# Expert rows placed, stored and fetched by DMA instead of by selection matmuls

### What does this kernel compute?

```python
def moe_swiglu(x, w_router, wg, wu, wd):
    logits = (x @ w_router).astype(F32)
    top_v, top_i = lax.top_k(logits, TOP_K)
    top_w = jax.nn.softmax(top_v, axis=-1)
    combine = jnp.einsum('blk,blke->ble', top_w, jax.nn.one_hot(top_i, N_EXPERTS, dtype=F32)).astype(x.dtype)
    y = jnp.zeros_like(x)
    for e in range(N_EXPERTS):
        y = y + combine[..., e:e + 1] * swiglu(x, wg[e], wu[e], wd[e])
    return y
...
for l in range(DEPTH):
    mix, new = mixer_block(rmsnorm(h, prm['g_mix'][l]), st, wl, lb_all[l])
    h = h + mix
    u = rmsnorm(h, prm['g_ffn'][l])
    if l % 2 == 0:
        h = h + swiglu(u, prm['w_ff_gate'][j], prm['w_ff_up'][j], prm['w_ff_down'][j])
    else:
        h = h + moe_swiglu(u, prm['w_router'][j], prm['w_ex_gate'][j], prm['w_ex_up'][j], prm['w_ex_down'][j])
    pg = jax.nn.sigmoid(rmsnorm(h, prm['g_ple'][l]) @ prm['w_ple_gate'][l])
    h = h + pg * (p[l] @ prm['w_ple'][l])
```

### What was edited?

The token rows (`utok`) are written by six indirect DMA transfers into a DRAM table `xrows`, each row at expert * 96 + rank; 96 rows are loaded per expert into `xtok` and transposed (`turn_in`), from expert 1 on. The rows `yg` of experts 0 to 6 are stored into `yrows`; in the last expert six indirect transfers fetch the two rows of each token, VectorE weighs and sums them (`weigh`), and 24 transposes (`turn_back`) bring them to the layout of `h`. The first expert still gathers by matmul, and the last one still scatters by matmul, after its `down`. The places are worked out on VectorE after the routing; parts of the tables are cleared in layer 0.

```diff
@@ -178,6 +178,13 @@
         lbt = sb("lbt", [128, 8, 2])
         lbv = sb("lbv", [128, DEPTH, 2, 2])
         ridx = sb("ridx", [128, 3, 8], U32)
+        place = sb("place", [128, 2, 3], U32)
+        plc = sb("plc", [128, 2, 3, 12])
+
+
+        ROWS = NE * CAP + 3 * 128
+        xrows = nc.dram_tensor("xrows", (ROWS, DM), F32, kind="Internal").ap()
+        yrows = nc.dram_tensor("yrows", (ROWS, DM), F32, kind="Internal").ap()
 
         at = [0]
...
+        sts2 = sts[:, :, :, :].rearrange("p q b n -> p (q b n)")
+        uf = u[:, :, :].rearrange("p k t -> p (k t)")
+        ychoice = ((sts2[:, 0:DM], sts2[:, DM:2 * DM], stm[:, :, :, :].rearrange("p q b t -> p (q b t)")),
+                   (uf[:, 0:DM], uf[:, DM:2 * DM], sth[:, :, :, :].rearrange("p q b t -> p (q b t)")))
+
         hid = mix[:, 0:FT * T].rearrange("p (f t) -> p f t", f=FT)
 
...
@@ -520,6 +539,16 @@
 
         @block.gpsimd
         def _(pool):
+            nc.gpsimd.memset(clear, 0.0).then_inc(clear_set, 1)
+
+            def clear_rows(rows, r0, r1):
+
+                n = (r1 - r0) * DM // 128
+                flat = rows[r0:r1].rearrange("r c -> (r c)").rearrange("(p f) -> p f", p=128)
+                for f in range(0, n, 1792):
+                    w = min(1792, n - f)
+                    pool.dma_start(flat[:, f:f + w], clear[:, 0:w]).then_inc(rows_clear, 16)
+
             for l in range(DEPTH):
                 if l:
...
+                    pool.wait_ge(clear_set, 1)
+                    clear_rows(xrows, CAP, NE * CAP)
+                    clear_rows(yrows, (NE - 1) * CAP, ROWS)
 
                 def store(dst, src):
...
@@ -570,6 +603,27 @@
                 pool.wait_ge(*ml_dve.at(l, "br"))
                 pool.dma_start(pt, pT[l]).then_inc(ple_in, 16)
             pool.wait_ge(out_sem, 16 * N_OUTS[0])
+            pool.wait_ge(rows_clear, 16 * N_CLEAR)
+            pool.wait_ge(*rt_dve.at(0, "place"))
+            pool.wait_ge(*rt_act.at(0, "utok2"))
+            for t, (t0, t1) in enumerate(TT):
+                for c in range(2):
+                    pool.indirect_dma_start(xrows[:, :], bass.IndirectOffsetOnAxis(place[0:t1 - t0, c, t:t + 1], 0),
+                                            utok[0:t1 - t0, t, :], None).then_inc(xrows_in, 16)
+            pool.wait_ge(xrows_in, 16 * 6)
+            pool.dma_start(xtok[0:CAP, :], xrows[CAP:2 * CAP]).then_inc(xtok_in, 16)
+            for e in range(NE - 1):
+                pool.wait_ge(main["yg"], e + 2)
+                pool.dma_start(yrows[e * CAP:(e + 1) * CAP], yg[0:CAP, :]).then_inc(yrow_out, 16)
+                if e < NE - 2:
+                    pool.wait_ge(main["xg_pe"], e + 3)
+                    pool.dma_start(xtok[0:CAP, :], xrows[(e + 2) * CAP:(e + 3) * CAP]).then_inc(xtok_in, 16)
+            pool.wait_ge(yrow_out, 16 * (NE - 1))
+            for t, (t0, t1) in enumerate(TT):
+                for c in range(2):
+                    pool.indirect_dma_start(ychoice[c][t][0:t1 - t0, :], None, yrows[:, :],
+                                            bass.IndirectOffsetOnAxis(place[0:t1 - t0, c, t:t + 1], 0)).then_inc(ychoice_in, 16)
+            pool.wait_ge(ychoice_in, 16 * 6)
 
         N_CONSTS = 16
...
@@ -1168,6 +1222,27 @@
                                         utok[:, t, k * 128:(k + 1) * 128], sel[:, t, :], start=(t == 0), stop=(t == 2))
                     last.then_inc(x["xg_pe"], 1)
 
+                def turn_in(e, bank):
+
+                    pe.wait_ge(xtok_in, 16 * e)
+                    for k in range(KT):
+                        last = nc.tensor.transpose((Q0, Q1)[bank][:, k // 4, (k % 4) * CAP:(k % 4 + 1) * CAP],
+                                                   xtok[0:CAP, k * 128:(k + 1) * 128], ID[0:CAP, 0:CAP])
+                    last.then_inc(main["xg_pe"], 1)
+
+                def turn_back(k):
+
+                    if k == 0:
+                        pe.wait_ge(main["yg"], NE)
+                    if k % 2 == 0:
+                        pe.wait_ge(mixed, k // 2 + 1)
+                    if k >= 2:
+                        pe.wait_ge(main["hadd"], KT + k - 1)
+                    for t, (t0, t1) in enumerate(TT):
+                        last = nc.tensor.transpose(Q2[:, k % 2, t0:t1], ychoice[0][t][0:t1 - t0, k * 128:(k + 1) * 128],
+                                                   ID[0:t1 - t0, 0:t1 - t0])
+                    last.then_inc(main["scat"], 1)
+
                 def ready(x, e, c0, i):
 
...
@@ -1202,7 +1277,10 @@
 
                 def down(x, e, c0, bank):
 
-                    pe.wait_ge(x["hadd"], e * KT + c0 * KT)
+                    if x is over:
+                        pe.wait_ge(x["hadd"], e * KT + c0 * KT)
+                    elif e == NE - 1:
+                        pe.wait_ge(x["hadd"], 2 * KT)
                     pe.wait_ge(x["hidt"], e * RND + (c0 * RND + RND - 1))
                     Y = [Q2[:, 0, 0:256], Q2[:, 1, 0:256], (Q0, Q1)[bank][:, 0, 0:256]]
...
@@ -1222,7 +1300,7 @@
                 def sel_turn(x, e, c0):
 
                     pe.wait_ge(x["selw"], e + (c0 + 1))
-                    pe.wait_ge(x["yg"], e + (c0 + 1))
+                    pe.wait_ge(x["yg"], NE + 1 if x is main else e + (c0 + 1))
                     for t, (t0, t1) in enumerate(TT):
                         last = nc.tensor.transpose(Q2[0:CAP, 0, t0:t1], selw[0:t1 - t0, t, :], ID[0:t1 - t0, 0:t1 - t0])
                     last.then_inc(x["selt_pe"], 1)
@@ -1230,7 +1308,7 @@
                 def scatter(x, e, c0, t):
 
                     if t == 0:
-                        pe.wait_ge(x["selt"], e + (c0 + 1))
+                        pe.wait_ge(x["selt"], 2 if x is main else e + (c0 + 1))
                     if t >= 2:
                         pe.wait_ge(x["hadd"], e * KT + (c0 * KT + t - 1))
                     mmul(Q2[:, t % 2, 0:T], yg[0:CAP, t * 128:(t + 1) * 128], selt[0:CAP, :], start=True, stop=True).then_inc(x["scat"], 1)
@@ -1259,20 +1337,18 @@
                             half_round(main, e, 1, r, 0, bank)
                             if r:
                                 hid_turn(main, e, 1, r - 1, 1 - bank)
-                            if e and r == 1:
-                                sel_turn(main, e - 1, 1)
-                            if e and r and r % 2 == 0:
-                                scatter(main, e - 1, 1, r - 2)
-                                scatter(main, e - 1, 1, r - 1)
+                            if e == NE - 1 and r >= RND - 4:
+                                turn_back(2 * (r - RND + 4))
+                                turn_back(2 * (r - RND + 4) + 1)
                             half_round(main, e, 1, r, 1, bank)
                         if e < NE - 1:
                             pe.wait_ge(main["hid"], e * RND + RND + RND - 1)
-                            gather(main, e + 1, 1, 1 - bank)
+                            turn_in(e + 1, 1 - bank)
                         hid_turn(main, e, 1, RND - 1, bank)
                         down(main, e, 1, bank)
-                    sel_turn(main, NE - 1, 1)
+                    sel_turn(main, 0, 1)
                     for t in range(KT):
-                        scatter(main, NE - 1, 1, t)
+                        scatter(main, 1, 1, t)
                     return over_flag
 
                 def expert_over(e, c0):
...
@@ -1700,6 +1776,8 @@
 
                 def take_y(x, e, c0, bank):
                     act.wait_ge(x["slab_done"], e * N_X + (c0 * N_X + N_X))
+                    if x is main and e:
+                        act.wait_ge(yrow_out, 16 * e)
                     Y = [Q2[:, 0, 0:256], Q2[:, 1, 0:256], (Q0, Q1)[bank][:, 0, 0:256]]
                     for q in range(3):
                         av(yg[TW * q:TW * q + TW, 768:1024], Y[q][3 * TW:, :], ACT.Copy)
@@ -1728,13 +1806,11 @@
                             silu(main, e, 1, r, bank)
                             if r:
                                 take_hid(main, e, 1, r - 1, 1 - bank)
-                            if e and r == 1:
-                                take_sel(main, e - 1, 1)
                         if e < NE - 1:
                             take_xg(main, e + 1, 1, 1 - bank)
                         take_hid(main, e, 1, RND - 1, bank)
                         take_y(main, e, 1, bank)
-                    take_sel(main, NE - 1, 1)
+                    take_sel(main, 0, 1)
                     return over_flag
 
...
@@ -2209,6 +2285,8 @@
                 dve.wait_ge(*hg_dve.at(l, "o"))
                 sample_state(hg_dve, hg_pe, sth, egc[:, :, NPB:]).then_inc(*hg_dve.did(l, "ss"))
                 dve.wait_ge(*hg_dve.at(l, "ss"))
+                if l == 0:
+                    dve.wait_ge(rows_clear, 16 * N_CLEAR)
                 norm_gate(hg_dve, hg_act, tt(6), tt(8), pr(l, "hnorm"), hgg, 1)
                 dve.wait_ge(*hg_dve.at(l, "br"))
 
...
@@ -2431,6 +2509,23 @@
                     dve.wait_ge(x["scat"], e * KT + (c0 * KT + t + 1))
```

(73 more changed lines are left out.)

### What does the profiler show before the change?

How to read it: one execution, slowest core, us unless ns; L and a number is a source line. 1 busy time by engine, 2 the same in 40 slices (tenths; PEclk the granted TensorE clock), 3 DMA queues, 4 the chain that set the end, 5 groups by cost and what they waited for, 6 DMA issues and landing times.

```text
span 2201.5 us, 53357 instructions
## 1 busy us (share of the span) xinstructions
PE 2126.1 (97%) x24524; PEld 1537.2 (70%) x24524; DVE 733.9 (33%) x1610; ACT 415.4 (19%) x871; POOL 25.3 (1%) x49
## 2 busy tenths in 40 slices
PE   6999999999999999999999999999999999999987
PEld 4766667768999976676677666766666566666655
DVE  4343454535766443543454421010101010000113
ACT  2411442111000023213522111011111011011112
POOL 0000000000000000000000000000000000000000
PEclk9999999999999999999999999999999999999999
DMA  6222222233334443122222328989898988989850
GB/s 246 96 78 79 87 88 80 92 124 131 135 134 151 138 148 126 68 80 88 96 71 98 115 96 317 393 308 387 320 365 338 353 343 341 354 322 382 318 224 24
DMA packets 64326, 425.68 MB, mean 193 GB/s; under 512 B 7648, under 2 KB 9952, under 8 KB 20192
## 3 DMA queue, kind: packets, MB, share of 16 engines
q1 hardware_dynamic: 59936, 408.58, 50.1%
q0 software_dynamic: 3472, 12.89, 1.5%
q10 hardware_dynamic: 688, 0.72, 0.1%
HBM read 414.58 MB, written 7.58 MB: 192 GB/s over the span
## 4 chain that ended last, share of the span: by engine, by line
PE 92%; DVE 4%; ACT 1%; issue 1%; DMA 1%; POOL 0%; DVEq 0%; SPq 0%; ACTq 0%
PE PJ L606 27%; PE Q L1190 17%; PE Q L1123 7%; PE Q L1218 6%; PE Q L1219 5%; PE PJ L1123 5%; PE Q L1191 4%; PE PJ L725 3%; PE Q L618 2%; PE Q L1167 2%; PE Q L1236 2%; PE Q L591 1%; PE Q L631 1%; PE Q L613 1%; PE PJ L1199 1%
## 5 line engine op out<-in xcount | busy, mean ns | idle before, releaser
L606 PE MATMUL PJ<-u,ring 128*128 128x320 f32 x2112 | 599.3, 438 | 11.4 <-ACT mix L1451 6.8
L606 PEld LDWEIGHTS PJ<-u,ring 128*128 128x128 f32 x2112 | 398.3, 191 | 184.0 <-issue 19.4
L1190 PE MATMUL Q<-ring,mix 128*32 128x256 f32 (+1 forms) x4224 | 289.9, 361 | 1.1 <-ACT mix L1676 0.9
L1191 PE MATMUL Q<-mix 128*32 128x256 f32 (+1 forms) x1344 | 281.0, 362 | 0.0
L1190 PEld LDWEIGHTS Q<-ring,mix 128*32 128x32 f32 x4224 | 170.2, 110 | 73.8 <-issue 9.2
L2428 DVE TENSOR_TENSOR mix<-mix,Q 128x256 f32<-128x256 f32 (+1 forms) x72 | 28.7, 399 | 576.4 <-PE Q L1191 351.1
L1191 PE MATMUL Q<-ring,mix 128*32 128x256 f32 (+1 forms) x960 | 197.7, 361 | 0.0
L1190 PE MATMUL Q<-mix 128*32 128x256 f32 (+1 forms) x2688 | 189.5, 363 | 0.0
L1191 PEld LDWEIGHTS Q<-mix 128*32 128x32 f32 x1344 | 142.9, 109 | 11.0
L1190 PEld LDWEIGHTS Q<-mix 128*32 128x32 f32 x2688 | 107.5, 109 | 59.6 <-issue 9.1
L1218 PE MATMUL Q<-mix 128*32 128x256 f32 x1728 | 129.7, 379 | 0.0
(11 more groups left out here) (459 smaller groups left out, 2773.5 us busy)
## 6 DMA issues: line engine op xcount, KB each, us to landing
ring<-in_slabs_dram SPq DMA_DIRECT2D x122, 1024.0 KB, 4.9
ring<-in_xslabs_dram SPq DMA_DIRECT2D x110, 1024.0 KB, 7.2
mix<-in_xslabs_dram SPq DMA_DIRECT2D x106, 1024.0 KB, 7.3
ring<-in_xslabs_dram SPq DMA_DIRECT2D x38, 768.0 KB, 5.6
mix<-in_xslabs_dram SPq DMA_DIRECT2D x26, 768.0 KB, 6.1
sts<-in_st_ssd_dram POOLq DMA_DIRECT2D x2, 1024.0 KB, 8.8
out_ssd_s_dram<-sts POOLq DMA_DIRECT2D x2, 1024.0 KB, 4.1
cst<-in_cst_dram SPq DMA_DIRECT2D x1, 1678.0 KB, 14.8
```

The costliest lines, as they stand in the source:

```text
L606: last = mmul(out, w[:, k - k0, j * 128:(j + 1) * 128], rhs[:, k, :], start=(start and k == k0), stop=(stop and k == k1 - 1))
L1190: mmul(out[TW * t:TW * t + TW, :], xg[:, k, TW * t:TW * t + TW], wa[:, k, :], start=(k == 0), stop=(k == KT - 1))
L1191: last = mmul(out[3 * TW:, :], xg[:, k, TW * a:TW * a + TW], wb[:, k, :], start=(k == 0), stop=(k == KT - 1))
```

### How long did it take before?

| | us |
|---|---|
| median of 3 runs | 2204.55 (2203.76 to 2207.89) |
| span of the profiled execution | 2201.5 |
| TensorE busy in the span | 2126.1 (97%) |
| VectorE busy | 733.9 (33%) |
| ScalarE busy | 415.4 (19%) |
| GpSimd busy | 25.3 (1%) |

### What was predicted before the run?

TensorE was taken to bound the expert stage: 75 us removed less 15 us of added transposes gives 60 us off 2204.5, ideally 2144.5 us. With about 6 us of waits it predicted 2150 us, range 2138 to 2174.

### Did it help?

Run time went down by 2.3%.

| | before | after |
|---|---|---|
| median, us (lowest to highest) | 2204.28 (2203.76 to 2207.89) | 2156.59 (2154.82 to 2158.55) |
| ratio, 95% interval | 1 | 0.9774 [0.9759, 0.9789] |
| span of the profiled execution, us | 2201.5 | 2156.5 |
| TensorE busy in the span, us | 2126.1 | 2072.0 |

The profiled execution after took the longest of its four (2158.55 us), and the runs of the kernel before, here and beside the experiments, differ by up to 7 us (2200.90 to 2207.89), so the two spans lie 45.0 us apart and the medians 47.7.

A forecast was written before the change was run, and what follows sets the result against it.

The forecast's parts named there:

- allowance for waits: Expert stage: TensorE waiting for weights and late result rows in the last expert take back together about 6 us.
- TensorE sets the pace and its work counts one for one: Expert stage, about 800 us: TensorE is always busy, so net 60 us taken off it shortens the kernel equally.
- two prices: TensorE in the expert stage: added transposes at 0.19 us each, 80 taking 15 us; seven removed returns worth 37 us.
- a margin of only 4 to 5 per cent: Weight stream per expert: about 385 GB/s needed against 403 seen when free; a few microseconds of TensorE waiting.
- some microseconds: Last expert: rows stored, fetched behind the weight stream and weighed on VectorE in time for the sixth round; size not given separately.
- The prediction's slower rival: Weight stream: if 347 GB/s is its limit, added rows cost 30 us, giving about 2235 us; chance of slower 0.05.
- Its count of the added rows: DMA row traffic: 13 x 0.4 MB per expert and 5.2 MB indirect, some 10.5 MB.

### Why was the prediction nearly right, and 6.6 us too low?

The main cause of the gain: gathers and returns by matmul left TensorE, the engine that sets the pace. With groups of eight transposes, 0.72 us each, in the place of gathers of 5.44 us, and with the return matmuls of some 5 us gone from the rounds, an expert went from 100.4 to 91.0 us. With only the way in changed it was 95.7 us, and with only the way back 95.7 us too: 4.7 us each, 9.4 together. The kernel took 2204.28 us before, 2156.59 after, 2174.09 with the way in alone and 2190.55 with the way back alone.

The forecast by parts, beside the two profiled executions (us; the medians moved by 47.7, these two spans by 45.0). A part ends at the ScalarE copy that takes an expert's tokens, gathered or transposed, from TensorE's output:

| part | forecast | measured |
|---|---|---|
| up to the first gather's copy | 0 | +6.3 |
| from there to the copy for the last expert | -59.0 | -60.7 |
| last expert and end | -0.7 | +9.4 |
| allowance for waits | +6 | (in the rows above) |
| sum | -54 | -45.0 |

- That TensorE sets the pace and its work counts one for one: right. The second row holds seven gathers, six returns and 56 transposes. That it comes within 1.7 us is partly luck, as two prices were off in opposite directions: the transposes of the way in took 0.09 us each (0.72 us for eight) and not 0.19, which saved 5.6 us more than forecast over 56; a return gave 4.7 us and not 5.25, which saved 3.1 us less over six. (The prediction took 0.57 us, a busy time, for the return's three transposes; from their start to the next group's, 1441.60 to 1442.09, it is 0.49.) One expert after took 92.0 us instead of 91.0.
- That the weight stream had a margin of only 4 to 5 per cent and would cost a few microseconds: the margin was enough. From expert 0 to the last one the trace shows no wait of TensorE for a slab of weights, and with the row traffic of experts 0 to 5 doubled the kernel took 2156.24 us at 402 to 404 GB/s.
- That the last expert would cost "some microseconds", with weights and all about 6 us: this is the term that was mis-sized. The last expert and the end cost 10.1 us more than the -0.7 of the sum. Of these, 6.5 us are one wait: VectorE waited for the fetched rows, which landed at 2017.5, and weighed them for 8 us in front of the product of round 4 (counted from 0), which TensorE needed. The granted clock fell to 0.50 during this wait; TensorE's first 3.6 us of work behind it ran at that level, at about half speed (0.43 us from one group of products to the next, 0.22 otherwise), which cost about 1.8 us. With the weighing one round later the wait was 0.5 us, the clock stayed at 1.00 there, and the kernel took 2150.95 us. The remaining 1.8 us lie behind the start of the last expert's return matmuls: 70.2 us from there to the end, 68.3 before, with a clock of 0.66 on average in the first 20 us, against 0.78 before. The prediction looked at whether the rows would come in time for the transposes, and not at what else stood behind the weighing in VectorE's order.
- The prediction had no term for what comes ahead of the expert stage. That was wrong, by a small amount: of the 6.3 us, 1.2 come where both DRAM tables are cleared at the start beside the first weights (the three kernels with both clearings were 1.2 us behind there, at about 92 us; two with only one of them were not behind at all). The rest goes with short stretches at half clock: the granted clock was 0.98 in five stretches of 100 us of the changed kernel's first 1300 and in two of the kernel before's, by an estimate from these some 1.7 us each, 5.1 for the three more. Whether the change calls them forth was not tried and stays open; three of the four experiments had only three short ones, and the clock at half over the first gather besides.
- The prediction's slower rival, that 347 GB/s was all the weight stream could hold, so that the added rows would cost 30 us, is out: the changed kernel's transfers ran at 399 GB/s. Its count of the added rows is a little short, with 13 loads and stores of 0.4 MB where the kernel has 14; with the indirect transfers they come to 10.7 MB and not 10.5.

### What carries over to other kernels?

Where one engine is busy all the time, price a change by the work that leaves this engine, start to start in its timeline, and check the added traffic against a stretch in which the transfers ran unhindered. A late batch of work on a helper engine needs a place in that engine's order behind what the pace-setting engine asks for next: here one round later was worth 5.6 us. That the halves of this change added up to the whole (45.7 and 47.7 us) is a sign that no second limit was met; the doubled row traffic, which cost nothing, is the test of it.

### What was not expected of the hardware?

- The fetches of 2.6 MB beside the full weight stream: six GpSimd instructions of 0.9 to 1.0 us, the last begun at 1995.77, and its rows landed by 2017.5, 21.7 us after it began. The Trainium skill, Perfetto Trace Analysis, section "DMA Instruction — SWDGE (GPSIMD)", says that such an instruction ends in the profile when its descriptors have been generated and not when the data have moved; the trace agrees: the last instruction ended 0.91 us after its start, some 21 us ahead of its rows.
- A store of 0.39 MB took 7.3 us from issue to landing in the last expert while the weights streamed. The Trainium skill, DMA: Bandwidth & Descriptors, section "Anatomy of one DMA — SWDGE (gpsimd) path", fits 2.0 us and the bytes at 436 GB/s to a single transfer, 2.9 us here by an estimate from it; beside the stream it was over twice that.
- The clock fell within TensorE's 6.5 us wait (2019.35 to 2025.84): in windows of half a microsecond it is 1.00 up to 2022.5, 0.50 from 2023.0 to 2029.0 and 1.00 again from 2029.5. Of the 6.8 us or so at the lower level (1.2 of 2.4 GHz) TensorE worked in the last 3.6, so they cost about 1.8 us.
